# Tile 7's program on two cores of eight: prompt tiles 0 to 5 given out over two cores in place of three

## The chip, the cores and the metric

The kernel runs on one Trainium2 chip with all 8 of its NeuronCores. They lie on two dies, cores 0 to 3 on the one and 4 to 7 on the other. Each core has a TensorE (PE, matmuls, with PEld for its weight loads), a VectorE (DVE), a ScalarE (ACT), a GpSimd (POOL) and a SyncE (SP, which issues most DMAs here), and 16 DMA engines. All cores are started together with the same program and do not talk to each other. The time of the kernel is that of its slowest core, in device microseconds (us). Less is better.

## The reference

One step of a two-layer hybrid encoder runs over a prompt of 1024 tokens and, apart from it, over a sample of 64 new tokens that has 2048 cached keys. With `D = 1024` a layer computes:

```python
u = rms_norm(h, norm_g) @ w_in          # q, k, v, gate | indexer q, k, weights | retention q, k, v, gate
k = rms_norm(a_k); q = rms_norm(a_q)
score = sum over 8 indexer heads of relu(q_idx . k_idx) * w_idx    # chunk-causal
idx = top_k(score, 256)                  # the keys each token attends to
attn = softmax(q . k[idx]) @ v[idx]
ret = rms_norm(retention(rotary(r_q), rotary(r_k), r_v))           # carries a state along the sequence
h = h + concat(attn * silu(a_gate), ret * silu(r_gate)) @ w_out
h = h + sigmoid(rms_norm(h) @ ple_gate) * (p @ ple_proj)
```

Outputs are the last hidden states, and of both layers the new keys, values, indexer keys and the final retention state. A prompt token sees only keys of its own chunk of 64 and of earlier ones; so tile t (128 tokens) needs the tiles 0 to t of the layer below, and no later one.

## The kernel before

The prompt is cut into eight tiles of 128 tokens, tiles 0 to 7, and the sample is a ninth (`SAMPLE`). No core sends anything to another. Instead each core computes for itself all that its own last-layer tiles need: in layer 0 every tile of its list, in layer 1 only keys, values and retention state for the list and the full layer for the tiles that it owns. This is written down in one table, `ROLES` (line 63), whose entries are (core, tiles of layer 0, tiles owned in layer 1):

- core 0: tiles 0 to 7, owns 7
- core 1: tiles 0 to 6, owns 6
- core 4: tiles 0 to 5, owns 5
- core 5: tiles 0 to 4, owns 3 and 4
- core 6: tiles 0 to 2, owns 0, 1 and 2
- core 2: the sample
- cores 3 and 7 have no entry and do nothing

All roles are in one program. Each core reads its number from memory (`nc.values_load`, line 115) and then goes down a nest of comparisons: `roles(n)` (lines 143 to 152) emits for entry n of the table `If_eq(role, core)`, the whole of `program(...)` for it, and in the `Else` the comparison of entry n + 1. The order of the table is the order of the comparisons; each of the five engine queues walks the nest for itself. The programs are straight-line code, so a core that is not entry n branches over all instructions of that entry.

```python
core, tiles, own = ROLES[n]
with nc.If_eq(role.val, core):
    program(nc, I, O, core, tiles, own, PS, lasting, sets, (q_spill, g_spill, h_spill, p_spill))
if n + 1 < len(ROLES):
    with nc.Else():
        roles(n + 1)
```

`program` is a row of stages, each a `nc.Block()` that ends with a barrier of the five engines: keys and values with the first weights (line 487 in layer 0, line 806 in layer 1), attention queries and gates (1956), indexer scores (2161), top-k search beside retention (2380), attention with output projection and the gate (2859). In layer 1 a core with one owned tile does the last four in one block (line 1398), with two or more owned tiles in the blocks 1956 to 2859 again. Weights are read from memory in pieces of 128 x 512 fp32, split by ACT (line 353) into a high fp16 part, and by DVE (360) or POOL (367, 369) into a low one; products then take three fp16 matmuls (line 381, or 1766 in the one-tile block).

The first stage touches the steps of the prediction most. At its head SP issues the first two hidden tiles (line 501), five pieces of `w_kvi` (348), the third hidden tile, then the constants with the cosine and sine tables, whose size grows with the number of tiles (267, 270), then the other three pieces of `w_kvi`. POOL starts with a memset (587). PE begins with transposes of tile 0 (718); its key and value projection needs all eight pieces, and ACT takes the result out of PSUM with the instruction of line 567.

On the host `owner = {t: core for core, _, own in ROLES for t in own}` (line 3329) picks from which core's outputs a tile is taken; of two entries that own the same tile, the later one in the table wins.

Of the kernel before, what the change touches and what calls it, by code (L numbers as in the profile page):

```python
# [62 lines left out]
ROLES = [  # L63
    (0, list(range(8)), [7]),
    (1, list(range(7)), [6]),
    (4, list(range(6)), [5]),
    (5, list(range(5)), [3, 4]),
    (6, list(range(3)), [0, 1, 2]),
    (2, [SAMPLE], [SAMPLE]),
]  # L70

# [3261 lines left out]
```

## Time and profile before

| | us |
|---|---|
| runs (median of 3) | 1062.71 |
| lowest and highest | 1062.18, 1063.88 |
| profiled execution, span of the slowest core (core 0) | 1062.1 |
| spans of the other cores with work: 1, 5, 4, 6, 2 | 949.6, 890.5, 851.2, 793.8, 788.6 |
| cores 3 and 7 | 35.0, 36.1 |
| busy on core 0: PE, DVE, ACT, POOL | 935.0, 731.2, 548.0, 420.1 |

The span of a core goes from its first to its last instruction. The profiled execution has no time beside the span of its slowest core. Busy is the time in which an engine had an instruction at work; branches, semaphore instructions and the issue of DMAs are not counted. "PEclk" and "clock" are the granted clock of TensorE as a share of its full 2.4 GHz.

### The profile page before, as it was taken

What the parts mean: (1) busy time and instruction counts of PE and PEld (TensorE: products, weight loads), DVE (VectorE), ACT (ScalarE), POOL (GpSimd) and SP (SyncE); (2) the same over time, 40 slices, a digit from 0 to 9 for tenths busy, and PEclk for the clock granted to TensorE, in tenths of its full rate; (3) what the DMA queues carried; (4) which work ended last, traced back from release to release, by engine and by line L of the source; (5) the groups of instructions that cost most, each with busy time, mean ns of one, the idle gap of its engine ahead of it and who ended that gap; (6) DMA issues with size and microseconds to landing.
All of it is one profiled execution on the core that took longest, in us unless ns stands there. A gap on an engine that the chain in (4) does not pass through costs nothing. (4 is left out here: it accounts for less than half of the span.)

```text
span 1062.1 us, 16415 instructions; the slowest of 8 cores (35.0 to 1062.1 us)
## 1 busy us (share of the span) xinstructions
PE 935.0 (88%) x5844; PEld 521.3 (49%) x5844; DVE 731.2 (69%) x1478; ACT 548.0 (52%) x1039; POOL 420.1 (40%) x573
## 2 busy tenths in 40 slices
PE   3878986999999999977999989997999879997985
PEld 2543432444455555554666655543555534453552
DVE  3865786676988887946898887525565757668642
ACT  4735663985133334316677666414334447683651
POOL 1850002632244444333434332102433547888380
PEclk8989998999999999987999999999999999998998
DMA  6522202351100001005333433217443223333120
GB/s 217 154 75 80 60 20 80 119 159 40 41 21 11 20 11 61 1 0 151 120 108 120 135 95 114 66 40 232 144 140 103 72 81 97 121 99 100 52 89 23
DMA packets 52826, 92.28 MB, mean 87 GB/s; under 512 B 8448, under 2 KB 18176, under 8 KB 52736
## 3 DMA queue, kind: packets, MB, share of 16 engines
q1 hardware_dynamic: 52320, 91.06, 27.5%
q8 instruction: 48, 0.79, 0.3%
q14 instruction: 42, 0.34, 0.1%
q10 hardware_dynamic: 416, 0.09, 0.0%
HBM read 74.35 MB, written 16.78 MB: 86 GB/s over the span
## 5 line engine op out<-in xcount | busy, mean ns | idle before, releaser
L381 PE MATMUL PS<-W,H 128*128 128x512 f16 (+1 forms) x2304 | 510.1, 377 | 17.8 <-DVE U L2271 9.6
L381 PEld LDWEIGHTS PS<-W,H 128*128 128x128 f16 x2304 | 224.2, 99 | 260.2 <-DVE U L2271 11.5
L1766 PE MATMUL PS<-W,H 128*128 128x512 f16 x552 | 128.2, 388 | 5.1 <-DVE H L400 3.3
L353 ACT ACTIVATE W<-U,cols 128x512 f16<-128x512 f32 (+1 forms) x168 | 114.0, 707 | 21.2 <-DMA U<-w_chunks 13.6
L367 POOL TENSOR_SCALAR U<-U,cols 128x512 f32<-128x512 f32 (+1 forms) x84 | 74.9, 891 | 113.4 <-ACT W L353 111.6
L369 POOL TENSOR_TENSOR W<-U,W 128x512 f16<-128x512 f32 x88 | 110.8, 1259 | 7.3
L1156 DVE TENSOR_SCALAR_CACHE_REDUCE KIT<-SC,cand,rank 128x384 bf16<-128x384 f32 (+1 forms) x124 | 107.8, 870 | 3.1
L1766 PEld LDWEIGHTS PS<-W,H 128*128 128x128 f16 x552 | 54.4, 100 | 70.0 <-issue 7.1
L360 DVE SCALAR_TENSOR_TENSOR W<-U,cols,W 128x512 f16<-128x512 f32 (+1 forms) x88 | 78.0, 903 | 11.2 <-ACT W L353 10.4
L2989 ACT ACTIVATE U<-PS 128x512 f16<-128x512 f32 (+3 forms) x96 | 46.1, 487 | 49.1 <-PE PS L3159 48.9
L3110 DVE SCALAR_TENSOR_TENSOR U<-PS,U 128x512 f16<-128x512 f32 (+3 forms) x96 | 52.7, 552 | 26.0 <-ACT U L2989 25.6
L1083 ACT ACTIVATE KIT<-SC,st 128x896 bf16<-128x896 f32 (+3 forms) x62 | 67.5, 1089 | 5.8 <-POOL st L1094 3.5
L2466 POOL TENSOR_TENSOR U<-U,cosT 128x1024 f32<-128x1024 f32 x8 | 18.8, 2356 | 89.4 <-DVE U L2512 89.4
L400 DVE SCALAR_TENSOR_TENSOR H<-PS,H 128x512 f16<-128x512 f32 x68 | 44.9, 684 | 12.0 <-ACT H L394 11.8
L2952 ACT ACTIVATE KIT<-KIT,st 128x128 f32<-128x128 f32 (+7 forms) x64 | 49.3, 771 | 6.9 <-DVE st L3041 6.7
L3148 PE MATMUL PS<-KP,U 128*128 128x512 f16 (+3 forms) x192 | 44.3, 344 | 7.8 <-DVE st L3033 4.2
L3033 DVE CUSTOM_DVE_ANT_0 KIT<-PS,SC 128x128 f32<-128x128 f32 (+7 forms) x64 | 47.9, 749 | 4.6 <-PE PS L3148 4.5
L3159 PE MATMUL PS<-ident,KIT 128*128 128x128 f32 x288 | 49.7, 282 | 1.4 <-ACT KIT L2952 1.4
L2427 ACT ACTIVATE U<-PS 128x512 f32<-128x512 f32 x8 | 4.8, 597 | 84.0 <-PE PS L381 84.0
L2247 POOL TENSOR_SCALAR st<-st 128x8 f32<-128x8 f32 x8 | 1.6, 199 | 117.3 <-DVE st L2267 117.3
L394 ACT ACTIVATE H<-PS 128x512 f16<-128x512 f32 x68 | 38.3, 591 | 17.2 <-PE PS L1774 6.0
L3175 PE MATMUL PS<-V,U 128*128 128x64 f16 x864 | 41.6, 194 | 2.8 <-DVE U L3110 2.8
(288 smaller groups left out, 1489.2 us busy)
## 6 DMA issues: line engine op xcount, KB each, us to landing
U<-w_chunks SPq DMA_DIRECT2D x176, 256.0 KB, 3.3
U<-x_prompt SPq DMA_DIRECT2D x16, 512.0 KB, 4.7
p_spill<-U SPq DMA_DIRECT2D x8, 512.0 KB, 5.3
h_spill<-U SPq DMA_DIRECT2D x8, 512.0 KB, 2.8
U<-h_spill SPq DMA_DIRECT2D x8, 512.0 KB, 4.8
KIT<-p_spill SPq DMA_DIRECT2D x8, 512.0 KB, 5.7
U<-w_kvi SPq DMA_DIRECT2D x16, 164.0 KB, 4.6
q_spill<-U SPq DMA_DIRECT2D x8, 256.0 KB, 3.6
```

Source lines behind the costliest of these rows:

```text
L353: nc.scalar.activation(hi, stage, ACT.Copy, scale=gain).then_inc(S("whi"), 1)
L360: nc.vector.scalar_tensor_tensor(lo, stage, gain, hi, ALU.mult, ALU.subtract).then_inc(S("wlo"), 1)
L367: nc.gpsimd.tensor_scalar(stage, stage, gain, 0.0, ALU.mult, ALU.add).then_inc(S("wscaled"), 1)
L369: nc.gpsimd.tensor_tensor(lo, stage, hi, ALU.subtract).then_inc(S("wlo_pool"), 1)
L381: last = nc.tensor.matmul(b.ap[0:r, 0:w], H16[:, x, k, here], slot[:, y, k, 0:w], start=k == 0 and x + y == 0, stop=k == KT - 1 and x == 1)
L1083: nc.scalar.activation(SIGNS[:, 0:length(t)], source(k), ACT.Sign, bias=bound(k), accum_out=tally(k)).then_inc(S("tally"), 1)
L1156: nc.vector.tensor_scalar(MARKS[:, 0:length(t)], tile_scores(j), cand[:, j:j + 1].bitcast(f32), rank[:, j:j + 1], ALU.is_ge, ALU.add, accu ...
L1766: last = nc.tensor.matmul(b.ap, H16[:, x, k, here], slot[:, y, k, :], start=starts and k == ks[0] and x + y == 0, stop=stops and k == ks[- ...
L2952: nc.scalar.activation(lg, lg, ACT.Exp, bias=NM[:, g % 4:g % 4 + 1], accum_out=DEN[:, 8 * (i % 2) + h:8 * (i % 2) + h + 1]).then_inc(S("pr ...
L3033: nc.vector.tensor_tensor_reduce(out=lg[:, a:a + w], in0=b.ap[:, 0:w], in1=bias, scale=HD ** -0.5 / (Q_SCALE * K_SCALE), scalar=-3e38, op0 ...
L3110: nc.vector.scalar_tensor_tensor(lo, src, P_SCALE, hi, ALU.mult, ALU.subtract).then_inc(b.freed, 1)
L3159: last = nc.tensor.transpose(b.ap[0:k, j * P:j * P + P], logits(g)[:, kt * P:kt * P + k], ident[:])
```

## The change

Three entries of the table change. Core 6 gets the entry of core 0, word for word: eight tiles, owns 7. Core 4 keeps six tiles and owns 4 and 5 in place of 5 alone. Core 5 goes over tiles 0 to 3 and owns all four; before it went over 0 to 4 and owned 3 and 4. The order of the cores in the table stays: 0, 1, 4, 5, 6, 2. By line 3329 the outputs of tile 7, and with it the prompt's keys, values and states, are now taken from core 6; core 0 computes them as before.

```diff
 ROLES = [
     (0, list(range(8)), [7]),
     (1, list(range(7)), [6]),
-    (4, list(range(6)), [5]),
-    (5, list(range(5)), [3, 4]),
-    (6, list(range(3)), [0, 1, 2]),
+    (4, list(range(6)), [4, 5]),
+    (5, list(range(4)), [0, 1, 2, 3]),
+    (6, list(range(8)), [7]),
     (2, [SAMPLE], [SAMPLE]),
 ]
```

## Rows read from the trace of the kernel before

**Rows 1.** Four cores: span and mean granted TensorE clock.

```profile
core 0: 1062.1 us, clock 0.961
core 4: 851.2 us, clock 0.942
core 5: 890.5 us, clock 0.917
core 6: 793.8 us, clock 0.836
```

**Rows 2.** Timeline, core 0's start: start us, duration us, instruction, idle before.

```profile
2.28 0.11 POOL L587 MEMSET half<- 128x16 f32 x1 [1.85 <-issue]
...
6.19 0.95 SPq L267 DMA_DIRECT2D kg<-k_norm_g  x2
...
9.10 2.79 PE L718 MATMUL PS<-ident,U 128*128 128x128 f32 x12 [9.10 <-DVE U L644]
...
27.57 0.44 ACT L567 ACTIVATE U<-PS 128x328 f32<-128x328 f32 x1 [3.45 <-PE PS L381]
```

**Rows 3.** Timeline, core 6's start.

```profile
23.73 0.11 POOL L587 MEMSET half<- 128x16 f32 x1 [23.31 <-issue]
...
28.57 0.96 SPq L267 DMA_DIRECT2D kg<-k_norm_g  x2
...
33.13 2.79 PE L718 MATMUL PS<-ident,U 128*128 128x128 f32 x12 [33.13 <-DVE U L644]
...
46.82 0.45 ACT L567 ACTIVATE U<-PS 128x328 f32<-128x328 f32 x1 [4.39 <-PE PS L381]
```

**Rows 4.** Timelines of cores 1, 4, 5 and 2, in this order: POOL's first memset.

```profile
5.69 0.11 POOL L587 MEMSET half<- 128x16 f32 x1 [5.26 <-issue]
...
11.38 0.11 POOL L587 MEMSET half<- 128x16 f32 x1 [10.96 <-issue]
...
18.25 0.11 POOL L587 MEMSET half<- 128x16 f32 x1 [17.83 <-issue]
...
28.81 0.11 POOL L587 MEMSET half<- 128x16 f32 x1 [28.37 <-issue]
```

**Rows 5.** Comparisons of the nest (L149), core 3: ns min/median/max, first to last start.

```profile
L149 POOLq COMPARE_BRANCH  x5: 45/45/50, 2.1 to 23.6; - x5
L149 PEldq COMPARE_BRANCH  x5: 4121/4782/6090, 2.5 to 22.3; - x5
```

**Rows 6.** Stretches of core 0: length, PE, PEld, DVE, ACT, POOL busy, PEclk, DMA, GB/s.

```profile
0.00:27.50 27.50, 8.95 (x42) 6.46 (x43) 8.87 (x17) 11.52 (x21) 3.16 (x14) 0.81 0.64 210
27.50:81.40 53.90, 41.61 (x265) 27.57 (x263) 39.73 (x97) 30.96 (x68) 37.67 (x66) 0.94 0.39 113
```

**Rows 7.** End of stage 487, POOL's barrier, cores 0, 4, 5, 6 in this order.

```profile
L487 POOLq EVENT_SEMAPHORE  x2: 17/17/17, 81.3 to 81.4; - x2
...
L487 POOLq EVENT_SEMAPHORE  x2: 17/17/17, 80.5 to 80.6; - x2
...
L487 POOLq EVENT_SEMAPHORE  x2: 17/17/17, 86.5 to 86.5; - x2
...
L487 POOLq EVENT_SEMAPHORE  x2: 17/17/17, 82.3 to 82.4; - x2
```

**Rows 8.** Core 4: barriers that end layer 0 and layer 1's first stage.

```profile
L2859 POOLq EVENT_SEMAPHORE  x2: 17/17/17, 555.4 to 555.5; - x2
L806 POOLq EVENT_SEMAPHORE  x2: 17/17/17, 656.0 to 656.1; - x2
```

**Rows 9.** Core 5: last stage's barrier in layers 0 and 1; layer 1's first stage.

```profile
L2859 POOLq EVENT_SEMAPHORE  x4: 17/17/17, 488.7 to 885.8; - x4
L806 POOLq EVENT_SEMAPHORE  x2: 17/17/17, 574.8 to 574.8; - x2
```

**Rows 10.** Core 6: the same two barriers.

```profile
L2859 POOLq EVENT_SEMAPHORE  x4: 17/17/17, 394.6 to 789.5; - x4
L806 POOLq EVENT_SEMAPHORE  x2: 17/17/17, 465.7 to 465.8; - x2
```

## The prediction

> **What bounds the kernel now.** I read the list of cores first, because the cores share nothing and the slowest one is the time. Core 0 takes 1062.1 us, 112.5 us more than the next, core 1 with 949.6 in the small table [rows 1]; with PE busy for 935.0 of it (same table) it is filled by its own work. Its program, its inputs and its place in the table stay as they are. So the change can make the kernel faster only if core 0 itself becomes faster through what other cores do, and it makes it slower as soon as any changed core needs more than core 0. The rest is thus one question for each of the cores 4, 5 and 6: when does it end?
>
> Second I read the timelines of the starts, since the same program runs from two places in the table. The reader is to see the first memset of POOL: 2.28 us on core 0 [rows 2], then 5.69, 11.38 and 18.25 us on cores 1, 4 and 5 [rows 4], 23.73 us on core 6 [rows 3], and 28.81 us on core 2 [rows 4]. That is the order of the table, not the order of the core numbers and not that of the dies. Before that memset none of these cores does anything for its role.
>
> Third I read the comparisons themselves. On the idle core 3 POOL's five comparisons of line 149 last 45 ns each but start from 2.1 to 23.6 us; PE's last 4.1 to 6.1 us each [rows 5]. So the walk costs 21.5/4 = 5.4 us per entry that is passed, though the instruction itself is short. The Trainium skill has a rule for this: "Runtime: NRT & Kernel Launch", section on instruction fetch mechanics, says that a taken branch to a target outside the fetched window stops the engine until its page has been fetched. The trace agrees, with some 5.4 us from one comparison to the next.
>
> **The change part by part.**
>
> *Core 6, the start.* It stays the fifth entry and passes the same four programs, of which the third and fourth change a little in length. The earliest bound for how much later it runs than core 0 comes from the memsets: 23.73 - 2.28 = 21.45 us. From the issue of the constants on SP it is 28.57 - 6.19 = 22.4 us, and from PE's first transposes 33.13 - 9.10 = 24.0 us [rows 2, 3]. By the time at which the first tile's keys and values leave PSUM it is 46.82 - 27.57 = 19.25 us [rows 2, 3]: core 6 made up some, but with three tiles of cosine and sine ahead of the last `w_kvi` pieces, where the new role has eight. Two tables of five more tiles are 2 x 5 x 32 KB = 320 KB; at the 210 GB/s that core 0 moves in its first 27.5 us [rows 6] they are 1.5 us (an estimate), which puts that point at 20.8 us. So the shift lies between 20.8 and 24.0 us, and 19.25 us is kept as the low end. I take 21.5 us, the memset's value, which is also near the middle.
>
> *Core 6, the rest.* From there on it does what core 0 does: same instructions, same sizes, same waits, no word from another core. A shift at the start is a shift at the end, unless a stage has slack that depends on absolute time. Only the first stage is suspect. It ends at 81.4, 80.6, 86.5 and 82.4 us on cores 0, 4, 5 and 6 [rows 7], although they start 21 us apart and have 8, 6, 5 and 3 tiles. That looks like a common end, but I read it as two things that cancel here: a later start with fewer tiles. On core 0 the stretch from the first tile's values to the end of the stage is 53.9 us, with PE busy 41.6, DVE 39.7 and POOL 37.7 of it [rows 6]: real work for seven more tiles, with some 12 us of PE idle. Core 6 has 35.6 us there (46.8 to 82.4) for two more tiles. With eight it must take between 41.6 and 53.9 us plus what other traffic adds. I take core 0's 53.9, so nothing is absorbed; the low end is priced as a rival below.
>
> *The end.* Both run the same last stage, and after the last barrier only comparisons and semaphore clears of the nest follow. Core 5's tail from its last barrier to the end of its span is 890.5 - 885.8 = 4.7 us, core 6's 793.8 - 789.5 = 4.3 us [rows 1, 9, 10]. Entry number hardly matters there: 0 us.
>
> *Core 4, now tiles 4 and 5.* Layer 0 is unchanged: it ends at 555.5 us, and layer 1's first stage at 656.1 [rows 8]. Then the one-tile block is replaced by the four blocks with two tiles. The trace has no such pair with six tiles. Core 5 has a pair, 3 and 4, whose four blocks take 885.8 - 574.8 = 311 us [rows 9]. That is the low end. Tiles 4 and 5 see 640 + 768 = 1408 keys against 512 + 640 = 1152; if all the time went with keys it would be 311 x 1.22 = 380 us, the high end. With 4.7 us of tail core 4 ends between 972 and 1041 us; I take 1005. It stays beneath core 0 even at the high end.
>
> *Core 5, now tiles 0 to 3, all owned.* For layer 0 and the next stage, core 6 had three tiles and got there at 465.8 us [rows 10], core 5 had five and got there at 574.8 [rows 9]; four tiles lie near 520. The last four blocks with tiles 0, 1 and 2 took 789.5 - 465.8 = 323.7 us [rows 10]. Over the same blocks in layer 0 two more tiles cost (488.7 - 86.5) - (394.6 - 82.4) = 90 us [rows 7, 9, 10], so one costs 45. Sum: 520 + 324 + 45 + 5 = 894 us, and 940 if the one tile cost the whole 90. Not the end either.
>
> *Other cores.* Core 0 and core 1 stay; the traffic that changes is on the other die. I cost it at nothing for core 0; at the worst it is some us of the first stage.
>
> **The sum.** 1062.1 + 21.5 = 1083.6 us for the profiled execution; the median of the runs lies 0.6 us above its span (1062.71 to 1062.1), so 1084 us, +2.0%. The own range of this case is 19.25 to 24.0 us of shift with 2 us either way for traffic: 1080 to 1089.
>
> **Rivals.**
>
> *Part of the shift is absorbed in the first stage.* For it: the common end of that stage, the 12 us of idle PE in core 0's stretch, and core 7, which is idle beside core 6. Against it: PE, DVE and POOL are all over two thirds busy there, so not much can be pressed out. If PE ran without a gap, core 6 would end the stage at 46.8 + 41.6 = 88.4 us, 7 us after core 0; time 1062.7 + 7 = 1070. Half of that gives 1077. Chance 0.10 for under 1078.
>
> *Not slower: the other die's TensorE clock.* Core 0 has a mean grant of 0.961 [rows 1]. As the levels are 1.2 and 2.4 GHz, that is 7.9% of its span, some 84 us, at the lower one, which costs at most half of that, 42 us. If core 6 spent only half as long at the lower level, the shift of 21 us would be paid back and core 0 would be the end again at 1062.7. It decides from a grant of 0.98 on. Against it: cores 4, 5 and 6 had 0.942, 0.917 and 0.836 [rows 1], lower as their PE is less busy, and nothing reaches 0.98. Chance 0.03.
>
> *Not slower: the walk is nearly free for a core that has real work.* The four comparisons at 45 ns would give 0.2 us and 1062.9 us. Core 6's own memset at 23.73 us speaks against it [rows 3]. The Trainium skill has such a price: "Advanced Engine Details and Errata", section on control flow timing, gives a compare-and-branch as about 108 ns; four of them would be 0.4 us and the time 1063.1. No more than the instruction is meant, by rows 5. Chance 0.02.
>
> *Slower still.* The same mechanism as the clock, the other way: if core 6 got core 4's 0.942, its lower-level share would rise from 7.9 to 11.6%, 39 us at half speed, at most 20 us of PE: up to 1104. For it only the lower grants of that die. Against it: they go with less PE work, which core 6 will no longer have. Chance 0.06 for over 1091.
>
> *Core 4 or 5 sets the end.* That needs core 4 over 1083 us, 42 above its high end: 0.01, and the time would be a little over the forecast.
>
> **Numbers.** Forecast 0.78, absorbed 0.10, not slower 0.05, later 0.07. A measurement here tells 0.2% (2.1 us) from no change. Over that bound slower holds the forecast, the absorbed and the later case: 0.94. In both not-slower cases core 0's own 1062.7 us remains, so they give same, 0.04, and I leave 0.02 for faster, should less traffic help core 0. The range for 8 in 10 goes a little out to both neighbours: 1074 to 1090.
>
> **What would show it.** In the profile after, core 6 is the slowest, core 0 stays at 1062 within 2 us, core 6's first memset stands at 22 to 25 us and its stage barriers lie 19 to 24 us behind core 0's, all by nearly the same amount: that is the sign of a pure shift. If the difference shrinks at the barrier of line 487 the absorption was real; if it grows or shrinks in the later stages, look at the clock. Core 4 should end near 1005, core 5 near 894. I am wrong if core 6 ends within 2 us of core 0, or if core 4 passes 1062.

## The result: slower by 2.3%, and core 6 is now the last

The changed kernel takes 1085.61 us as median of five runs (1080.02 to 1087.67), the kernel before 1062.18 us (1061.1 to 1063.88, five runs). The ratio is 1.0227 with a 95% interval of 1.0209 to 1.0246 (the two medians alone give 1.0221). The forecast was 1084 us in a range of 1074 to 1090. In any kernel here some executions show the cores of one die at a lower granted clock and some per cent longer, so the spans of core 0 and core 6 are given beside the times.

In the five executions core 6 spans 1078.2, 1084.7, 1083.9, 1080.0 and 1083.3 us, median 1083.3. Core 0 spans 1063.3, 1069.3, 1075.1, 1085.7 and 1062.8; the three long ones have grants of 0.944, 0.948 and 0.936 in place of 0.960 and 0.966, and in one of them core 0 is the last.

The profile after is of the fastest of the five. Its cores (span and granted clock), to be read against [rows 1]:

```profile
core 0: 1063.3 us, clock 0.960
core 1: 945.8 us, clock 0.962
core 4: 980.4 us, clock 0.932
core 5: 933.8 us, clock 0.884
core 6: 1078.2 us, clock 0.969
```

Its page, core 6, busy time of each engine and the start of the 40 slices; PE does the same 5844 matmuls and is busy for about as long as it was on core 0 (935.0 us before), but starts in the second slice:

```profile
PE 931.6 (86%) x5844; PEld 520.5 (48%) x5844; DVE 731.2 (68%) x1478; ACT 547.1 (51%) x1039; POOL 418.9 (39%) x573
...
PE   0487987899899999995999999998899978997985
```

The start of core 6 in the timeline, line by line what [rows 3] has:

```profile
24.01 0.11 POOL L587 MEMSET half<- 128x16 f32 x1 [23.59 <-issue]
...
29.97 0.92 SPq L267 DMA_DIRECT2D kg<-k_norm_g  x2
...
33.02 2.79 PE L718 MATMUL PS<-ident,U 128*128 128x128 f32 x12 [33.02 <-DVE U L644]
...
46.95 0.44 ACT L567 ACTIVATE U<-PS 128x328 f32<-128x328 f32 x1 [2.70 <-PE PS L381]
```

Although the role is now the long one, each of the four points stands within 1.4 us of where it stood. Then the ends of stages, POOL's barriers, of core 0 and below them of core 6:

```profile
L487 POOLq EVENT_SEMAPHORE  x2: 17/17/17, 81.6 to 81.7; - x2
L2380 POOLq EVENT_SEMAPHORE  x2: 17/17/17, 481.3 to 481.4; - x2
L2859 POOLq EVENT_SEMAPHORE  x2: 17/17/17, 725.0 to 725.1; - x2
L806 POOLq EVENT_SEMAPHORE  x2: 17/17/17, 857.4 to 857.5; - x2
L1398 POOLq EVENT_SEMAPHORE  x2: 17/17/17, 1058.8 to 1058.9; - x2
...
L487 POOLq EVENT_SEMAPHORE  x2: 17/17/17, 102.1 to 102.2; - x2
L2380 POOLq EVENT_SEMAPHORE  x2: 17/17/17, 499.9 to 500.0; - x2
L2859 POOLq EVENT_SEMAPHORE  x2: 17/17/17, 742.7 to 742.8; - x2
L806 POOLq EVENT_SEMAPHORE  x2: 17/17/17, 872.4 to 872.5; - x2
L1398 POOLq EVENT_SEMAPHORE  x2: 17/17/17, 1073.5 to 1073.6; - x2
```

Core 6 is behind core 0 by 20.5 us after the first stage, 18.6, 17.7, 15.0 and 14.7 us after the later ones. The shift is there at once, and in this execution a quarter of it is lost on the way, which is taken up below.

### The profile page after: what moved, and what is told of

It is laid out like the page before. It is cut to its first block and busy times, and to the rows that moved or that the text cites. A ratio compares the mean times of both kernels' runs of the same rounds, so it can differ in the third digit from the quotient of the medians.

```text
span 1078.2 us, 16439 instructions; the slowest of 8 cores (34.7 to 1078.2 us)
## 1 busy us (share of the span) xinstructions
PE 931.6 (86%) x5844; PEld 520.5 (48%) x5844; DVE 731.2 (68%) x1478; ACT 547.1 (51%) x1039; POOL 418.9 (39%) x573
## 5 line engine op out<-in xcount | busy, mean ns | idle before, releaser
L1766 PE MATMUL PS<-W,H 128*128 128x512 f16 x552 | 125.4, 382 | 4.2 <-DVE H L400 2.4
L353 ACT ACTIVATE W<-U,cols 128x512 f16<-128x512 f32 (+1 forms) x168 | 113.8, 707 | 15.3 <-DMA U<-w_chunks 11.3
L1766 PEld LDWEIGHTS PS<-W,H 128*128 128x128 f16 x552 | 53.9, 99 | 68.1 <-issue 5.1
L400 DVE SCALAR_TENSOR_TENSOR H<-PS,H 128x512 f16<-128x512 f32 x68 | 44.8, 683 | 12.1 <-ACT H L394 11.9
L718 PE MATMUL PS<-ident,U 128*128 128x128 f32 x64 | 11.5, 334 | 45.3 <-DVE U L644 35.0
L394 ACT ACTIVATE H<-PS 128x512 f16<-128x512 f32 x68 | 38.3, 592 | 18.5 <-PE PS L1774 6.8
```

The source lines that it names most:

```text
L353: nc.scalar.activation(hi, stage, ACT.Copy, scale=gain).then_inc(S("whi"), 1)
L1766: last = nc.tensor.matmul(b.ap, H16[:, x, k, here], slot[:, y, k, :], start=starts and k == ks[0] and x + y == 0, stop=stops and k == ks[- ...
```

## The experiments

Three explanations were on the table. *Walk*: the loss is the time in which core 6 goes past four other programs before its own. *Core or die*: the tile 7 program runs late or slow on core 6. *Load*: two long programs at once, or the regrouped cores 4 and 5, disturb each other. Each experiment ran beside the kernel before on the same chip. The first series holds the shared copy, the second place, the regrouping and the exchange; there the kernel before has a median of 1061.06 us, and its core 0 a median span of 1059.3. The second holds the duplicate, tile 7 on core 6, the idle neighbour and the near comparisons (1062.54 and 1060.2), the third the third, fifth and last places (1062.0 and 1060.4).

### One copy of the program for both cores

```diff
-    (6, list(range(8)), [7]),
...
-    per_core = [{**arrays, "role": _np.full((1, 1), core, _np.int32)} for core in range(CORES)]
+    per_core = [{**arrays, "role": _np.full((1, 1), 0 if core == 6 else core, _np.int32)} for core in range(CORES)]
```

> The regrouping is kept, but core 6 is given role number 0 by the host, so that it runs core 0's own copy of the program as the first entry of the table; the entry of its own is dropped. Theory of the walk (the shift is the way past four programs): core 6's first memset at 2.3 us in place of 24.0, its span within 3 us of core 0's, time 1062 to 1066. Rival, core or die (core 6 starts or runs late because of where it lies): memset near 24 and time 1078 to 1088. Rival, load (two cores with the long program disturb each other): memset at 2.3 us, but spans of 1070 and more on core 0, core 6 or both.

Measured: 1061.86 us median against 1061.06. POOL's first memset on core 6 (line 586 here, as the table is one line shorter):

```profile
L586 POOL MEMSET half<- x1: 112/112/112, 2.3 to 2.3; 128x16 f32 x1
```

In five of the six executions core 6 spans 1054.5 to 1057.8 us and core 0 1057.5 to 1062.0 us; the difference reached 4.5 us where 3 was written. In the sixth, 1134.55 us, core 6's grant was 0.868 and core 4 too was 60 us longer. Core 6 does all it did in the changed kernel, beside the same cores 0, 1, 4 and 5, and the loss is gone. That leaves the walk; core, die and load fall as the cause of the 23 us.

### The duplicate alone, and the regrouping alone

The duplicate alone (core 7, otherwise idle, takes core 6's old tiles), written against the changed table:

```diff
-    (4, list(range(6)), [4, 5]),
-    (5, list(range(4)), [0, 1, 2, 3]),
+    (4, list(range(6)), [5]),
+    (5, list(range(5)), [3, 4]),
     (6, list(range(8)), [7]),
     (2, [SAMPLE], [SAMPLE]),
+    (7, list(range(3)), [0, 1, 2]),
```

> The duplicate alone: cores 4 and 5 keep the roles of the kernel before, core 6 runs the tile 7 program as the fifth entry, and its old role (tiles 0 to 2) goes to the idle core 7 as the last entry. Theory of the walk: time as of the changed kernel, 1081 to 1087, core 6's memset at 24 us, core 7 ends near 790 to 800. If the regrouping of tiles 0 to 5 had a part in the loss, this would be well under that: 1062 to 1075.

Measured: 1082.31 us, ratio 1.0188 with an interval of 1.0147 to 1.0228: slower, and the interval holds the changed kernel's 1.0227. Core 6 spans 1077.1 to 1084.4 us, core 7 761.6 to 770.2, less than the 790 to 800 that I had written.

The regrouping alone, with the line of core 6 taken out of the changed table:

```diff
-    (6, list(range(8)), [7]),
```

> The other half of the change alone: tiles 0 to 5 over cores 4 and 5 as in the changed kernel, and core 6 has no entry and idles; tile 7 is taken from core 0. Theory: core 0 is the slowest again with 1062 to 1063, cores 4 and 5 stay at 980 and 934. If what is on cores 4 and 5 slowed core 0, it would end at 1065 to 1085, as it did in some executions of the changed kernel.

Measured: 1062.26 us over ten runs, ratio 1.0015 with an interval of 0.9997 to 1.0033: no difference. Core 0 spans 1057.8 to 1063.4 us. Within these intervals the whole change of time comes from the one entry of core 6.

### The place in the table

The same changed table with core 6's entry in other places. It passes one long program as second entry, two as third, four as fifth, five as last.

```diff
     (0, list(range(8)), [7]),
+    (6, list(range(8)), [7]),
     (1, list(range(7)), [6]),
...
-    (6, list(range(8)), [7]),
```

> The changed table with core 6's entry moved from fifth to second place. Theory of the walk: one program is passed in place of four, first memset of core 6 at 5.7 us, core 6's span 1065 to 1067, everything else (cores 1, 4, 5) starts some 5 us later, time 1064 to 1069. A shift that depends on the core and not on the place would leave 1078 to 1085.

> The changed table with core 6's entry in third place, so that it passes two long programs. Theory: memset at 11 to 12 us, core 6's span some 9 to 10 us above what core 0 takes, time 1069 to 1073. With a threshold instead of a sum (hidden up to some delay) it would be at 1062 to 1066.

> The changed kernel as it is, on the same chip as the two other places. Theory: memset at 24 us, time 1081 to 1086, between the two others in proportion to the memset.

> The changed table with core 6's entry moved from fifth to sixth and last place, so that it passes five long programs. Theory of the walk over long programs: first memset of core 6 at 29 to 30 us, 5 to 6 us more than in the changed kernel, and the time 5 us above that of the changed kernel on the same chip. A loss that belongs to the duplicate itself would leave the time where it is.

| place of core 6 | first memset, us | end of stage 487 on core 6, us | the same behind core 0, us | median span of core 6, us | median time, us |
|---|---|---|---|---|---|
| first (shared copy) | 2.3 | 78.1 | 0.2 | 1057.6 | 1061.86 |
| second | 6.2 | 84.1 | 5.4 | 1062.6 | 1064.23 |
| third | 12.4 | 91.9 | 11.3 | 1075.4 | 1076.92 |
| fifth | 23.9 | 101.6 | 21.8 | 1084.4 | 1086.46 |
| last | 27.9 | 108.2 | 25.5 | 1090.0 | 1091.24 |

The barrier rows behind the third column, for the second, third, fifth and last place:

```profile
L487 POOLq EVENT_SEMAPHORE  x2: 17/17/17, 84.1 to 84.1; - x2
...
L487 POOLq EVENT_SEMAPHORE  x2: 17/17/17, 91.8 to 91.9; - x2
...
L487 POOLq EVENT_SEMAPHORE  x2: 17/17/17, 101.5 to 101.6; - x2
...
L487 POOLq EVENT_SEMAPHORE  x2: 17/17/17, 108.1 to 108.2; - x2
```

Core 0's memset stands at 2.3 us in all five, so core 6 begins 0, 3.9, 10.1, 21.6 and 25.6 us behind it, and at the end of the first stage of the same execution it is 0.2, 5.4, 11.3, 21.8 and 25.5 us behind. So there is no amount of delay that the first stage hides.

The time goes up with the place too, but not as exactly. In the first row the time is set by core 0, so the spans of core 6 are to be compared: from the first place to the last the median rises by 32.4 us where the memset moves by 25.6. Taken against core 0 of the kernel before in the same series (the first two rows and the last three are from two chips), core 6 is longer by the delay of its memset and a rest of -1.8, -0.7, 4.9, 2.4 and 4.0 us, from the first place to the last. A rest of this size stands also where nothing is passed (tile 7 on core 6 alone, below: 5.3 us), and the largest, 8.8 us, with the near comparisons below. It differs from kernel to kernel, and its cause is open. It also makes the step of 12.7 us in time from second to third place, where the first stage's end moves by 7.8, and the third place missed its expected 1069 to 1073. The fifth place is 0.5 us over its range. The last place's memset came at 27.9 us where 29 to 30 was expected, and its time is 4.8 us over the fifth's, as expected.

### Cores 0 and 6 exchanged

```diff
-    (0, list(range(8)), [7]),
+    (6, list(range(8)), [7]),
...
-    (6, list(range(8)), [7]),
+    (0, list(range(8)), [7]),
```

> The changed table with the cores 0 and 6 exchanged: core 6 is entry one and core 0 entry five, both with the tile 7 program. Theory of the walk: core 0's memset at 24 us and core 0 the slowest. A pure shift gives core 0 1078 to 1086 and core 6 1056 to 1063. If core 6 gains on core 0 by its own place on the chip (the shift shrank from 20.5 us after the first stage to 14.7 at the end), core 0 loses 21 to 24 us and core 6 ends at 1055 to 1058; if the gain belongs to whoever starts later, core 0 ends at 1076 to 1080 and core 6 at 1062.

Measured: 1086.72 us; core 0, now the fifth entry, is the last in all six executions:

```profile
core 0: 1082.2 us, clock 0.971
...
core 6: 1057.9 us, clock 0.962
```

Over the six, core 0 spans 1082.2 to 1087.5 and core 6 1056.2 to 1059.7. The loss follows the place in the table. In medians core 0 loses 26 us against the kernel before, more than the 21 to 24 expected. The gap of 24 to 30 us is wider than in the changed kernel, which looked like core 6 being some 2 us quicker than core 0 with the same program. I tested that with the kernel before, twice.

### Tile 7 on core 6 alone, and core 0 with an idle neighbour

```diff
-    (0, list(range(8)), [7]),
+    (6, list(range(8)), [7]),
...
-    (6, list(range(3)), [0, 1, 2]),
+    (0, list(range(3)), [0, 1, 2]),
```

> The kernel before with the numbers of the cores 0 and 6 exchanged in the table: core 6 has tile 7 as entry one, core 0 has tiles 0 to 2 as entry five. No duplicate. In the run with one shared copy core 6 ended some 2 us before core 0. If that belongs to the core (core 7 beside it idle), the time is 2 us under the kernel before, about 1059. If it was chance or came from the duplicate, the two are equal within 1 us.

Measured: 1067.24 us over 12 runs, ratio 1.0042 with an interval of 1.0015 to 1.0069. Core 6 spans 1057.2 to 1069.0, with a median of 1065.5 against core 0's 1060.2. So it is no quicker than core 0; here it is some 5 us slower, and neither answer that I had written fits. So a part of the time of a few us goes with the core or the form of the kernel and not with the walk; in the shared copy the same core took 1057.6. What makes core 6 range over 12 us in this form is open.

```diff
-    (1, list(range(7)), [6]),
+    (3, list(range(7)), [6]),
```

> The kernel before with core 1's role (tiles 0 to 6) moved to the idle core 3, so that core 0 has an idle core 1 beside it. If the neighbour's traffic costs core 0 the 2 us by which core 6 was quicker with the same program, the time falls by 2 us to about 1059; if not, no change within 1 us. Core 3's span should be that of core 1, 945 to 950 us.

Measured: 1060.49 us, ratio 0.9984 with an interval of 0.9963 to 1.0005. That is no change that can be told, and the 2 us are not shown to come from the neighbour. It is the best version of this study by its median, but not one that is shown to beat the kernel before.

### Comparisons with nothing to branch over

Core 6 is second again, but with four more comparisons ahead of it, each over a body of one semaphore clear:

```diff
     (0, list(range(8)), [7]),
+    (3, [], []),
+    (3, [], []),
+    (3, [], []),
+    (3, [], []),
+    (6, list(range(8)), [7]),
     (1, list(range(7)), [6]),
...
-    (6, list(range(8)), [7]),
...
-                program(nc, I, O, core, tiles, own, PS, lasting, sets, (q_spill, g_spill, h_spill, p_spill))
+                if tiles:
+                    program(nc, I, O, core, tiles, own, PS, lasting, sets, (q_spill, g_spill, h_spill, p_spill))
+                else:
+                    nc.sync.sem_clear(range(lasting["s_const"].num, lasting["s_const"].num + 1))
```

> The changed kernel with core 6's entry second (as in the run before) but with four more comparisons between it and core 0's entry, each with a body of one semaphore clear for core 3, so that almost nothing is branched over. If the 5.4 us are the price of a comparison, core 6's memset moves from 6.2 to 27 us and the time to 1084 or more. If they are the price of a branch over a long program, the four near ones cost under 1 us together: memset at 6 to 7.5 us, time 1064 to 1067.

Measured: the memset of core 6 at 6.4 us, and the end of its first stage at 84.1 us as in the second place. The rows of core 6 (all line numbers are 7 higher here; line 156 is the comparison), with POOL's comparisons from the second one on and PE's last one:

```profile
L594 POOL MEMSET half<- x1: 112/112/112, 6.4 to 6.4; 128x16 f32 x1
...
L156 PEldq COMPARE_BRANCH  x7: 68/223/4076, 2.8 to 1059.0; - x7
...
L156 POOLq COMPARE_BRANCH  x5: 40/45/50, 5.6 to 6.3; - x5
...
L156 PEldq COMPARE_BRANCH  x1: 4076/4076/4076, 1059.0 to 1059.0; - x1
...
L494 POOLq EVENT_SEMAPHORE  x2: 17/17/17, 84.0 to 84.1; - x2
```

On POOL the four near comparisons and core 6's own start within 0.7 us, so each near one costs 0.17 us; the memset is only 0.2 us later than in the second place because the first pass, over core 0's program, was 0.4 us shorter this time. On PE the four near ones last 0.21 to 0.24 us and the one over core 0's program 3.5 us; the 4.1 us are the record at the end, which goes past all that is left of the table. Each of the five on the walk over long programs had 4.1 to 6.1 us [rows 5]. So the 5.4 us are not the price of a comparison but of branching over a long program. The rest of the expectation missed: the time is 1074.45 us as median, not 1064 to 1067, with core 6 between 1065.7 and 1075.6 us in five executions and 1103.4 in a sixth with a grant of 0.914. In the profiled one core 6 ends its last stage at 1058.8 us, 2.6 us after the second place's, and then has a tail of 6.9 us to the end of its span in place of 4.7. Where the other executions lost up to 10 us more is open; they were not profiled, and the time of this form shows nothing about the walk.

### What moves during the walk

The trace lists the transfers of two queues that carry instructions. The idle core 3 of the kernel before does nothing but the walk; from 2 to 24 us it has these, with the share of its DMA engines in 40 slices of 0.55 us:

```profile
DMA  0120000271200000005920000000068300000052
...
q14 instruction: 30, 0.25, 11.2%
q8 instruction: 9, 0.15, 4.9%
```

That is 0.40 MB in five bursts, which begin at about 2.6, 5.9, 11.9, 18.0 and 22.9 us, each near one of the five comparisons (POOL's start at 2.1, 5.3, 11.5, 17.4 and 23.6 us). In the shared copy, where nothing is passed, core 6 has no transfer of these two queues in its first 24 us. So instructions are fetched at each branch over a long program. The bursts last 1.1 to 2.2 us of each 5.4, and what fills the remaining time the trace does not show.

Nor is the price one of length: core 0's program is the longest of the table, and passing it is the cheapest step (3.4 us of memset, 5.69 less 2.28, [rows 2, 4]) of the five.

## Why the prediction was right, and where its steps were off

**Only core 0 or a changed core can set the time: right.** The regrouping alone gives 1.0015. That core 0 stays at 1062 within 2 us held in the profile (1063.3) and in the repeat of the third series (median 1060.4), but not over the five runs of the changed kernel, where its median is 1069.3; three of its spans there have lower grants, and whether the duplicate has a part in that was not tested.

**The shift of 21.5 us at the start: right in its mechanism, 1.4 us small at the end.** Memset 24.0 against 2.4 us on core 0 is 21.6. The shared copy, the five places and the exchange show that this delay is the loss, up to the rest of -2 to 9 us that differs from kernel to kernel (1.3 us in the changed kernel itself); the near comparisons show that it is made by the branches over long programs. One step inside it was off: 1.5 us were added for the larger tables, for 20.8 us of shift at the first tile's values. They stand at 46.95 us against core 0's 27.8, so 19.2 us as before the change, and the larger tables cost nothing there. In medians core 6 spans 1083.3 us in the changed kernel, and core 0 of the kernel before some 1060.4 (the run's 1062.18 less the 1.8 of the next point; the later series have 1059.3 to 1060.4), which makes the shift at the end 22.9 us.

**The span to the run's time: mis-sized, 0.6 us written, 1.8 us measured.** Of the changed kernel's five runs each lies 1.7 to 2.0 us above its own slowest span, and in the later series the kernel before lies 1.6 to 2.9 us above. I had set the span of one execution of before against the median of others; that execution was itself a long one. So the sum was 1062.1 + 21.5 + 0.6 where 1060.4 + 22.9 + 1.8 was measured: a base 1.7 us too long stood against 1.4 us of shift and 1.2 us of this term too few, and the forecast of 1084 came near the measured time in part by luck. (The measured terms give 1085.1; the median of the times, 1085.6, is that of another run than the median of core 6's spans.)

**Nothing absorbed in the first stage: right.** The rival of partial absorption rested on the common end of that stage [rows 7]. With eight tiles core 6 ends it at 102.2 us, and its stretch from the first tile's values takes 55.3 us, where core 0's in [rows 6] took 53.9:

```profile
46.90:102.20 55.30, 44.20 (x265) 28.89 (x262) 39.37 (x97) 30.66 (x68) 37.52 (x66) 0.88 0.37 110
```

The reader sees the same engine times for DVE, ACT and POOL, and PE longer by 2.6 us at a grant of 0.88 for 0.94. The common end before was a later start with fewer tiles, as read.

**The end of the span: right.** From the last barrier to the end of the span core 6 takes 4.6 us (1078.2 less 1073.6) and core 0 4.4, so the place in the table costs nothing there.

**The same shift at every barrier: wrong for the profiled execution, right for another.** I had written that a pure shift shows nearly the same amount at all barriers, and that a change means the clock. It went from 20.5 to 14.7 us. In the profile of the changed kernel in the third series it stayed (core 0, then core 6):

```profile
L487 POOLq EVENT_SEMAPHORE  x2: 17/17/17, 79.7 to 79.8; - x2
L2859 POOLq EVENT_SEMAPHORE  x2: 17/17/17, 719.5 to 719.6; - x2
L1398 POOLq EVENT_SEMAPHORE  x2: 17/17/17, 1056.2 to 1056.3; - x2
...
L487 POOLq EVENT_SEMAPHORE  x2: 17/17/17, 101.5 to 101.6; - x2
L2859 POOLq EVENT_SEMAPHORE  x2: 17/17/17, 743.2 to 743.3; - x2
L1398 POOLq EVENT_SEMAPHORE  x2: 17/17/17, 1079.9 to 1080.0; - x2
```

That is 21.8, 23.7 and 23.7 us. The largest single difference lies in layer 1's first stage, in which all do 664 matmuls. Its rows: core 6 and core 0 of the profile after, and core 6 of the third series.

```profile
742.80:872.50 129.70, 120.33 (x664) 66.14 (x664) 79.22 (x144) 54.81 (x112) 52.28 (x88) 1.00 0.40 130
...
725.10:857.50 132.40, 122.00 (x664) 66.70 (x664) 79.79 (x144) 54.93 (x112) 52.57 (x88) 0.99 0.41 128
```

```profile
743.30:877.80 134.50, 123.30 (x664) 67.39 (x664) 79.08 (x144) 55.02 (x112) 52.52 (x88) 0.97 0.40 126
```

At grants of 1.00, 0.99 and 0.97 the stage takes 129.7, 132.4 and 134.5 us with the same busy time of DVE, ACT and POOL. The length goes with the granted clock, where I had said one should look. The same holds in the rest of the profile after: core 6 is quicker than core 0 in four stages, by 1.0, 1.3, 0.9 and 2.7 us, and in all four its grant is 0.01 to 0.02 higher. That is a match and not a test, and what gives one execution the better grant is open. A rival had core 6 saved by its clock from a mean grant of 0.98 on; here it has 0.969 to core 0's 0.960, and 5.8 us of 20.5 are paid back, so the rival may be at work in this execution but falls far short. (Two slips in the prediction's arithmetic touch nothing: a grant of 0.961 is 7.8% of the span at the lower level, 83 us, and its three slower cases add up to 0.95, not 0.94.)

**Core 4 near 1005 us, at most 1041: 980.4.** The four blocks with tiles 4 and 5 took 323 us (976.1 less 653.1), close to the low end of 311, so little of the time grows with the keys, and my middle of the range was too high. **Core 5 near 894 us, 940 at the most: 933.8.** Its step was mis-sized: the four last blocks with tiles 0 to 3 took 408.9 us (929.4 less 520.5) where I had 369. The barriers, core 4 and then core 5:

```profile
L2859 POOLq EVENT_SEMAPHORE  x4: 17/17/17, 555.2 to 976.1; - x4
L806 POOLq EVENT_SEMAPHORE  x2: 17/17/17, 653.0 to 653.1; - x2
...
L2859 POOLq EVENT_SEMAPHORE  x4: 17/17/17, 441.6 to 929.4; - x4
L806 POOLq EVENT_SEMAPHORE  x2: 17/17/17, 520.4 to 520.5; - x2
```

I had taken layer 0's price for a tile, 45 us, for a fourth owned tile in layer 1, where it was 85 (408.9 less 323.7). In layer 0 the fourth tile did cost 44 us; in layer 1 the top-k stage takes 33 us more with four tiles than with three, as in layer 0, but the last stage 38 us more (186.6 against 148.4), where in layer 0 it is 6. Neither came near the end, so the time was not touched.

**The rival of a nearly free walk: fell.** The shared copy took away the loss by taking away the walk. The Trainium skill's page "Advanced Engine Details and Errata", section on control flow timing, has about 108 ns for a compare-and-branch. The near comparisons agree with its order: 0.17 us each on POOL and 0.21 to 0.24 us on PE. For the 5.4 us, the Trainium skill's page "Runtime: NRT & Kernel Launch", section on instruction fetch mechanics, states that a branch to a target out of the fetched window waits for its page. The trace agrees in that core 3 has a burst of instruction transfers near each of its five comparisons; that the wait is all fetch, and no other effect of the distance, was not measured apart.

## What to carry to other kernels

When roles of many cores sit in one program as a chain of comparisons, price each core's start by its place: here 5.4 us on average for each long program passed (single steps from 3.4 to 6.9 us in the kernel before, and no less for a short role), and 0.2 us for a near comparison. So the longest role goes first and cores with the same role take the same copy. Duplicating work on an idle core is free only if that core is not later than the original; and when predicting a maximum over cores, compare spans with spans, since the run's time had 1.3 to 2.9 us more here.

## What the runs showed that I had not expected

The spread of one program on one core is larger than 0.2%: the tile 7 program on core 6 alone, as first entry, took 1057.2 to 1069.0 us in 12 executions, and on core 0 with an idle core 1 it took 1054.6 to 1061.1. The start at one place varies too: core 5, fourth in the table, has its first memset at 14.2 us in the profile of the changed kernel and at 18.5 in its repeat in the third series, while core 6, fifth, has 24.0 and 23.9. And a branch over a long program holds PE's queue for 4.1 to 6.1 us on core 3's comparisons themselves, while on POOL the record of the comparison lasts 45 ns and the time shows only as the gap to the next one [rows 5]; a list of long instructions would miss it on four of the five engines.
